# A first mixer with early modulation tiles in places of their own, and experts whose gate and up projections share a tile

## The diff under test

The early `w_mod` chunks leave the weight ring: each half chunk has a place of its own, in the order 0, 2, 1, 3 (first half of the columns of shift and scale first). Tokens and context have separate semaphores, and the context's normalization moves behind the first `q` projection. The `mod_sums` for chunk 4 move ahead of `v`, and 8 and 9 are parted. The router's operands are loaded early, its shift row is worked out during the last unit of the scan, and its logits are taken as 16 x 256 and transposed. Gate and up of an expert are loaded side by side into tiles of 4 x 512 columns, with two transfers for each tile.

```diff
@@ order of the weights
+MOD_FIRST = (0, 2, 1, 3)
+MOD_SUMS = ((4,), (5,), (6,), (7,), (8,), (9,))
-    for c in range(4):
-        mod(c)
     cols(wi, 0, 4)
...
         if n < 20:
-            expert("moe_w_gate", n, 8, 256)
-            expert("moe_w_up", n, 8, 256)
+            for half in range(2):
+                expert(("moe_w_gate", "moe_w_up"), n, 4 * half, 4, 512)
         if n:
-            expert("moe_w_down", n - 1, 2, 1024)
+            expert(("moe_w_down",), n - 1, 0, 2, 1024)
@@ places
+        MFIRST = [r[:, :] for r in raw[0:3]] + [ar(o, 2048) for o in (0, 10240, 6144, 8192, 4096)]
+        HXX = ar(14336, 512)
@@ SyncE: the queue of transfers
+                if moe <= i < base["ret", 0]:
+                    for h, part in enumerate(src):
+                        w = nn // len(src)
+                        sp.dma_start(to[:, :, w * h:w * h + w], part).then_inc(s_ld[place[i]], 16)
...
-            for i in range(NR):
-                load(i)
+            load_first(0)
+            load_first(1)
             for i in range(2):
                 sp.dma_start(X[i], I["x"][0, 128 * i:128 * i + 128, :]).then_inc(*xin())
+            load_first(2)
+            load_first(3)
+            load(0)
+            load(1)
             for i in range(2):
-                sp.dma_start(XC[i], I["ctx"][0, 128 * i:128 * i + 128, :]).then_inc(*xin())
-            for i in range(NR, 13):
+                sp.dma_start(XC[i], I["ctx"][0, 128 * i:128 * i + 128, :]).then_inc(*cin())
+            load_mod(0)
+            load(2)
+            load_mod(1)
+            load_mod(2)
+            load(3)
+            sp.dma_start(CST[:, 128:], I["consts"][:, 128:C_END]).then_inc(*consts())
+            load_mod(3)
+            for i in range(4, 6):
                 load(i)
-            load_mod(0)
-            load_mod(1)
...
                 if i == moe + NR + 2:
-                    sp.wait_ge(*xr.at("x", "hg", 0))
-                    sp.dma_start(RW, I["router_w"].rearrange("(k p) e -> p k e", p=128)).then_inc(*router())
...
-                    sp.dma_start(ar(8576, 776), I["consts"][:, C_MOE:C_MOE + 776]).then_inc(*router())
@@ TensorE: the first mixer
                 columns(0)
                 mod_rows(0)
-                pe.wait_ge(*xin.all(4))
-                norm("hg_x", X, late=True)
-                rms_rows("hg_x")
-                mod_rows(1)
-                mod_cols(0)
-                norm("hg_c", XC, late=True)
-                rms_rows("hg_c")
-                mod_rows(2)
-                mod_cols(1)
                 pe.wait_ge(*rows.all(16))
                 for k in range(1, 5):
                     columns(k)
+                mod_rows(1)
+                pe.wait_ge(*xin.all(2))
+                norm("hg_x", X, late=True)
+                rms_rows("hg_x")
+                mod_cols(0)
+                mod_cols(1)
+                mod_rows(2)
                 mod_rows(3)
                 mod_cols(2)
                 mod_cols(3)
                 for j in range(4):
                     proj_b(("q", j), H16, 256, "hg_x" if j == 0 else None)
-                pe.wait_ge(*vlo.at("n", "hg_c", 2))
-                pe.wait_ge(*plo.at("n", "hg_c", 3))
+                    if j == 0:
+                        pe.wait_ge(*cin.all(2))
+                        norm("hg_c", XC, late=True, apart=SIDE)
+                        rms_rows("hg_c")
+                pe.wait_ge(*consts.all(1))
+                for n in MOD_SUMS[0]:
+                    mod_sums(n)
+                pe.wait_ge(*vlo.at("n", "hg_c", 3))
...
-                        for n in MOD_SUMS[2 * c + half]:
+                        for n in MOD_SUMS[2 * c + half + 1]:
                             mod_sums(n)
@@ TensorE: the experts
-                    for k in range(8):
-                        x = mm3(bank[ps][:, 256 * up:256 * up + 256], hh[:, k, :], hl[:, k, :], w[0][:, k, :], w[1][:, k, :],
-                                k == 0, k == 7)
+                    for k in range(4):
+                        q = 4 * half + k
+                        x = mm3(bank[ps][:, :], hh[:, q, :], hl[:, q, :], w[0][:, k, :], w[1][:, k, :], q == 0, q == 7)
...
-                pe.wait_ge(*router.all(4))
-                for k in range(8):
-                    x = pe.matmul(bank[7][:, 32:48], sh2[:, k:k + 1].to_broadcast([128, 128]), rw[:, k, :], start=k == 0,
-                                  stop=k == 7)
                 pe.wait_ge(*vec.at("rws"))
                 for k in range(8):
                     if k % 2 == 0:
                         pe.wait_ge(*(aps if k < 4 else vps).at("ft", "moe", k // 2))
-                    for i in range(2):
-                        x = pe.matmul(bank[7][:, 16 * i:16 * i + 16], FT[:, k, 128 * i:128 * i + 128], rws[:, k, :],
-                                      start=k == 0 and i == 0, stop=k == 7, skip_group_check=True)
+                    x = pe.matmul(bank[7][0:16, 0:256], rw[:, k, :], FT[:, k, :], start=k == 0, stop=k == 7)
                 x.then_inc(*mm("router"))
-                mod_late(5)
+                mod_late(1)
+                pe.wait_ge(*aps.at("logits"))
+                for i in range(2):
+                    x = pe.transpose(bank[7][:, 256 + 16 * i:272 + 16 * i], LGT[:, 128 * i:128 * i + 128], ident[0:16, 0:16])
+                x.then_inc(*trn("logits"))
+                mod_late(6)
@@ ScalarE: the first mixer
-                for c in range(4):
-                    take(2)
...
+                mod_out(0)
+                ac.wait_ge(*xin.all(2))
+                sum_squares(X, "hg_x")
+                rstd("hg_x")
+                mod_out(1)
+                split(0)
+                mod_out(2)
+                normed(0)
+                normed(1)
+                split(1)
+                mod_out(3)
+                normed(2)
+                normed(3)
+                ac.wait_ge(*cin.all(2))
+                sum_squares(XC, "hg_c", 4)
+                rstd("hg_c")
+                split(2)
+                products(0)
+                products(1)
```

More of the change, by code:

```diff
@@ L243, in build @@
         s_ld = [sem(f"raw{i}_landed") for i in range(NR + 2)]
+        s_modf = [sem(f"mod_first{i}_landed") for i in range(8)]
         first, rows, xin, consts = (Landed(sem(n)) for n in ("first_landed", "rows_landed", "x_landed", "consts_landed"))
+        cin = Landed(sem("ctx_landed"))
         gateb, router, fgl = (Landed(sem(n)) for n in ("gate_landed", "router_landed", "final_g_landed"))
@@ L273, in build @@
         twice = lambda ap: ap.rearrange("p (m n) -> p m n", m=1).to_broadcast([128, 2, 256])
-        items, base, whole = weights(I)
-        split_items = [i for i in range(len(items)) if i not in whole]
-        turn_of = {i: n for n, i in enumerate(split_items)}
+        items, base = weights(I)
+        parts_of = lambda i: 2 if base["moe"] <= i < base["ret", 0] and items[i][1] == 4 else 1
         place, held, had, turns, newest = [], [], [], list(range(NR)), {}
@@ L292, in build @@
             newest[turns[-1]] = i
[L293 to L301, removed]
+            had.append(sum(parts_of(j) for j in range(i + 1) if place[j] == turns[-1]))
         wlow = lambda i: wlv.at("w", i)
@@ L375, in build @@
         CW, cwt = SM[:, 18:38], SM[:, 38:46]
-        rw, rws = (t.rearrange("p (k e) -> p k e", k=8) for t in (RW, z(448, 128)))
+        rw = RW.rearrange("p (k e) -> p k e", k=8)
+        LGT = ar(9600, 256)[0:16, :]
         AG = [ar(9472 + 512 * i, 256) for i in range(2)]
@@ L511, in quiet, with load_first @@
                 sp.wait_ge(*xr.at("x", stage, 3))
+            def load_first(j):
+                for half in range(2):
+                    w = I["w_mod"][0][512 * half:512 * half + 512, 512 * MOD_FIRST[j]:512 * MOD_FIRST[j] + 512]
+                    sp.dma_start(MFIRST[2 * j + half].rearrange("p (k n) -> p k n", k=4),
+                                 w.rearrange("(k p) n -> p k n", p=128)).then_inc(s_modf[2 * j + half], 16)
             sp.dma_start(CST[:, C_ID:C_ID + 128], I["consts"][:, C_ID:C_ID + 128]).then_inc(*first())
@@ L527, in sync_program @@
+            sp.dma_start(RW, I["router_w"].rearrange("(k p) e -> p k e", p=128)).then_inc(*router())
+            sp.dma_start(RB, I["router_b"].rearrange("(o e) -> o e", o=1).to_broadcast([128, 16])).then_inc(*router())
+            sp.wait_ge(*trn.at("mod_cols", MOD_FIRST[2]))
             sp.dma_start(G1B[:, :], bm[0:1, 2048:3072].to_broadcast([128, 1024])).then_inc(*gateb())
[L528 to L531, removed]
+            for i in range(6, len(items)):
+                if i in (6, 8, 9, 10):
+                    n = 4 if i == 6 else 2 * i - 10
@@ L534, in sync_program @@
                 if i == moe + 2:
+                    sp.wait_ge(*mm.at("hg_sums", 3))
+                    sp.dma_start(ar(8576, 776), I["consts"][:, C_MOE:C_MOE + 776]).then_inc(*router())
                     for n in range(12, 16):
@@ L574, in take @@
                 nk = items[i][1]
```

(142 more changed lines are left out.)

145 lines of the change are left out of this document (65 added, 80 removed).

## What the kernel has to compute

```python
mod = silu(c) @ w_mod + b_mod            # w_mod: 1024 x 6144, 24 MB; mod_c the same for c_ctx
sh1, sc1, g1, sh2, sc2, g2 = split(mod, 6)
h_lat = rms_norm(x, norm1_g) * (1 + sc1) + sh1
h_ctx = rms_norm(ctx, norm1_g) * (1 + csc1) + csh1
q, v, zf, zb, g = split(h @ hg_w_in, 5)  # for h_lat and h_ctx; 1024 x 5120
...                                      # chunked scans in both directions
x = x + g1 * (y @ hg_w_out)
h2 = rms_norm(x, norm2_g) * (1 + sc2) + sh2
s = sigmoid(h2 @ router_w)               # 1024 x 16
...                                      # best group, two experts in it, weights
y += combine[:, e] * ((silu(h2 @ w_gate[e]) * (h2 @ w_up[e])) @ w_down[e])
x = x + g2 * y
```

## Where the time went without the edit

| what | value |
| --- | --- |
| time, median of 3 runs (lowest to highest) | 2075.4 us (2072.37 to 2078.18) |
| the profiled execution's own time | 2074.48 us |
| its span in the profile | 2072.8 us |
| granted TensorE clock over the span | 0.977 of full speed |
| TensorE matmul busy (PE) | 1958.0 us, 94% |
| VectorE busy (DVE) | 1321.5 us, 64% |
| ScalarE busy (ACT) | 1077.4 us, 52% |
| GpSimd busy (POOL) | 89.5 us, 4% |
| moved from and to memory | 355.43 MB, mean 171 GB/s |

### One profiled run, no edit

How to read it: one execution, slowest core, us unless ns; L and a number is a source line. 1 busy time by engine, 2 the same in 40 slices (tenths; PEclk the granted TensorE clock), 3 DMA queues, 4 the chain that set the end, 5 groups by cost and what they waited for, 6 DMA issues and landing times.

```text
span 2072.8 us, 27188 instructions
## 1 busy us (share of the span) xinstructions
PE 1958.0 (94%) x11265; PEld 1675.9 (81%) x11265; DVE 1321.5 (64%) x1663; ACT 1077.4 (52%) x1339; POOL 89.5 (4%) x42
## 2 busy tenths in 40 slices
PE   7799989999989999999988999999999999999998
PEld 2678888699979888888877788897788888888886
DVE  1547774578886466666697656647665675567564
ACT  2657664477764355544535544546544454555443
POOL 0390000000000000000000000000000000000000
PEclk9899999999999999999999999999999999999999
DMA  6781115398964535555530465552355555345552
GB/s 231 249 301 45 61 61 190 120 348 294 311 229 162 181 125 165 181 188 180 168 125 21 142 203 184 186 178 67 102 191 195 195 171 179 126 163 172 194 195 79
DMA packets 230052, 355.43 MB, mean 171 GB/s; under 512 B 7057, under 2 KB 179882, under 8 KB 229674
## 3 DMA queue, kind: packets, MB, share of 16 engines
q1 hardware_dynamic: 229378, 353.47, 50.9%
q10 hardware_dynamic: 552, 0.22, 0.0%
HBM read 352.62 MB, written 1.05 MB: 171 GB/s over the span
## 4 chain that ended last, share of the span: by engine, by line
PE 83%; DVE 8%; ACT 4%; DMA 2%; issue 1%; POOL 1%; SPq 0%; ACTq 0%; DVEq 0%; POOLq 0%
PE bank L582 12%; PE bank L583 12%; PE bank L584 12%; PE bank L618 12%; PE bank L599 5%; PE bank L600 5%; PE bank L601 5%; PE bank L616 5%; DVE wlo L1784 2%; PE bank L1126 2%; ACT whi L1269 1%; DVE ARENA L2403 1%; DMA raw<-in_hg_w_in 1%; PE bank L682 1%; ACT ARENA L1280 1%
## 5 line engine op out<-in xcount | busy, mean ns | idle before, releaser
L1784 DVE TENSOR_TENSOR wlo<-raw,whi 128x2048 fp32r<-128x2048 f32 x282 | 656.7, 2334 | 263.6 <-ACT whi L1269 263.2
L1269 ACT CAST whi<-raw 128x2048 fp32r<-128x2048 f32 x282 | 536.1, 1907 | 138.6 <-PE bank L584 118.6
L618 PE MATMUL bank<-HH,whi 128*128 128x512 f32 x1024 | 366.7, 398 | 4.7 <-DVE HH L1831 4.7
L582 PE MATMUL bank<-whi,YH 128*128 128x512 f32 x816 | 320.3, 393 | 7.0 <-DVE YL L2447 5.6
L599 PE MATMUL bank<-HH,whi 128*128 128x256 f32 (+1 forms) x1024 | 314.2, 307 | 10.5 <-DVE HL L2000 5.4
L583 PE MATMUL bank<-wlo,YH 128*128 128x512 f32 x816 | 319.4, 391 | 0.0
L584 PE MATMUL bank<-whi,YL 128*128 128x512 f32 x816 | 319.3, 391 | 0.0
L600 PE MATMUL bank<-HL,whi 128*128 128x256 f32 (+1 forms) x1024 | 306.6, 299 | 0.0
L601 PE MATMUL bank<-HH,wlo 128*128 128x256 f32 (+1 forms) x1024 | 306.3, 299 | 0.0
L616 PE MATMUL bank<-HH,wlo 128*128 128x256 f32 x896 | 252.0, 281 | 0.0
L618 PEld LDWEIGHTS bank<-HH,whi 128*128 128x128 f32 x1024 | 192.9, 189 | 48.5 <-issue 3.7
(11 more groups left out here) (372 smaller groups left out, 2354.1 us busy)
## 6 DMA issues: line engine op xcount, KB each, us to landing
raw<-in_ffn_w SPq DMA_DIRECT2D x128, 1024.0 KB, 5.3
raw<-in_ret_w_in SPq DMA_DIRECT2D x48, 1024.0 KB, 5.2
raw<-in_hg_w_in SPq DMA_DIRECT2D x20, 1024.0 KB, 5.5
ARENA<-in_w_mod SPq DMA_DIRECT2D x16, 1024.0 KB, 7.5
raw<-in_ret_w_out SPq DMA_DIRECT2D x16, 1024.0 KB, 4.9
raw<-in_moe_w_gate SPq DMA_DIRECT2D x13, 1024.0 KB, 7.4
raw<-in_moe_w_up SPq DMA_DIRECT2D x13, 1024.0 KB, 6.8
raw<-in_moe_w_down SPq DMA_DIRECT2D x12, 1024.0 KB, 8.0
```

Source lines behind the costliest of these rows:

```text
L582: pe.matmul(ps, lh, rh, start=start, stop=False)
L618: x = pe.matmul(bank[bs[m]][:, :], w[0][:, k, c], HW[:, k, :], start=k == 0, stop=k == 7, skip_group_check=True)
L1269: ac.copy(whi[n % NS][:, :], raw[place[i]][:, :]).then_inc(*whi_("w", i))
L1784: ve.tensor_tensor(wlo[n % NS][:, :], raw[place[i]][:, :], f32(whi[n % NS][:, :]), SUB).then_inc(*wlv("w", i))
```

## A guess before measuring

The start was taken as bound by transfers and their order, the router by a transfer and short matmuls, the experts by busy TensorE with transfers near peak; 8 + 7 + 3 = 18 us gave 2057 us, range 2043 to 2070.

## Timing with the edit

Change in run time: -1.2%.

The kernel after takes 2050.55 us (median of 4 runs, 2049.77 to 2051.38), the kernel before 2075.22 us (4 runs); the ratio is 0.9881, with a 95% interval from 0.9864 to 0.9898. The profiled execution of after has a span of 2048.4 us, 24.4 less than before's 2072.8.

A forecast was written before the change was run, and what follows sets the result against it.

The forecast's parts named there:

- The start, forecast at 8 us: Program start to end of z: early chunks stream without waiting, first q near 48 us; 8 of 12 us kept.
- The router, forecast at 8 less 1: Router: 6.19 us transfer off the path, 6.56 us matmuls replaced by 5 us work; 8, less 1 for shift row.
- The experts, forecast at 3: Experts: halving the matmul count saves some 6 us of issue in all; transfers may hold half, so 3.
- The 0.3 us of issue saved for each block: Experts: halving the matmul count saves about 0.3 us of issue per block, some 6 us in all.
- transfers near their peak may hold half of it: Experts: transfers at 310 GB/s, near their peak, may hold half of some 6 us saved, so 3.
- The other side: Start and experts: late casts delay products, GpSimd, v and z; smaller transfers starve experts; 2085 us, chance of slower 0.06.
- Its first link: Start: ScalarE's in-order casts, waiting for late tiles, hold the products back; no size of its own.
- The other layers should stay as they are: Outside the first block: only three stretches of that block are touched, other layers unchanged; no size given.

## Looking back

### Why the prediction was right in direction and too small

The forecast was 2057 us, 18 us less; measured are 2050.55 us, 24.7 less.

**Main cause.** The change is faster above all since the first mixer starts earlier: the first q matmul moves from 60.16 to 44.69 us, and the lead is still 15.4 us at the first mixer's output, of 27.7 us at the experts' last output. With three things of the start put back together (loads three half chunks at a time, chunks in the order 0, 1, 2, 3, tokens and context waited for ahead of the second chunk) the kernel took 2064.1 us and the lead at the first mixer's output fell to 1.0 us. Put back singly they made the first state product of the scan 5.1, 6.8 and 4.6 us later, so the order of TensorE's work (the second and third) has the larger part and the held loads the smaller.

**The start, forecast at 8 us, brought 15.4.** This is the term that was mis-sized most, in two steps.

The first step is the transfers. The prediction let the start's 10 MB end near 43 us, at the 258 GB/s of a busy stretch of the kernel before, and so put the first q near 48. That rate was of a queue that itself waited for buffers: in that stretch the next loads were issued at 102.7 us, when an addition of GpSimd that freed their place had just ended. GpSimd's line and that of the queue (SPq), both of the kernel before:

```profile
101.43 1.27 POOL L2598 TENSOR_TENSOR ARENA<-ARENA 128x512 f32<-128x512 f32 x1
```

```profile
102.72 0.92 SPq L507 DMA_DIRECT2D ARENA<-in_w_mod  x2
```

Left to run, the queue moved 379 GB/s between 20 and 60 us, ScalarE cast the first weight tile at 36.0 us, and the first q came at 44.7. The Trainium skill, "DMA: Bandwidth & Descriptors", section "Bandwidth", gives 341 GB/s for one transfer of 1 MB and 425 for 16 MB, both issued by GpSimd; this trace's 379, of a queue issued by SyncE, lies between. Nor was the start a matter of transfers in the main: with the loads held three at a time the chunks were multiplied just as early (done by 43.2 us against 43.6), and only 5.1 us of the scan's lead were lost, through weight tiles that landed later and held ScalarE's in-order program. The larger part was TensorE's own order: before, it waited 3.8 us for the context, 2.3 for the scale of the tokens' rows and 5.4 for the low part of the first q's operand, 11.5 us against 0.2, and 2.6 us of work for the context stood ahead of the first q.

The second step is what of it remains. Of the 12 us by which the first q was forecast to start earlier, the prediction kept only 8 at the end of z, since the same bytes, the context and GpSimd's sums were still to come. All of the lead was kept: 15.5 us at the first q, 15.8 at the scan. The context's normalization did become a new wait (TensorE 6 us idle between 60 and 80 us), but the stalls of before went in exchange: a wait of 6.7 us for GpSimd's sums, which ended at 102.8 us, is gone.

**The router, forecast at 8 less 1, brought 7.4** (33.80 to 26.44 us from the first addition to x to the first expert matmul). The sum came out, but not by its terms, so that the hit is in part luck. The transfer of the router's operands was counted with all of its 6.19 us, yet TensorE waited for only 2.79 of them, and a new wait took their place that the prediction did not have: ScalarE stands 8.7 us before the cast of an expert tile that lands at 349.3 us, ahead of its copies for the router, and TensorE waits 2.10 us for these. From x to the first matmul of the router it took 8.96 us before and takes 8.28 now, so taking the transfer off the path gave back 0.7 us net. The shift row's product left the place and gave 1.9, eight wide matmuls in place of sixteen short ones (the rows count each twice) gave 2.95 (6.56 to 3.61 us), and the work behind them, with the copy and the transposes, 1.8 (16.35 to 14.55). Part of the last two is TensorE's clock, which was not foreseen either: from 371.3 to 377.9 us, while the short matmuls ran, the granted clock was 0.52 before; in the kernel after it is 1.00 there. With the operands loaded late again and the shift row worked out behind them the stretch took 35.2 us and the kernel 2057.4. Neither the transfer nor ScalarE's wait was tried by itself.

**The experts, forecast at 3, brought 4.9** (214.35 to 209.42 us). The 0.3 us of issue saved for each block, which no row showed ahead of the runs, were right: with gate and up apart the 20 blocks take 193.57 us from first to last, together 187.87. The step "transfers near their peak may hold half of it" failed: transfers had room (358 GB/s in a stretch of 20 us from 400 us on, against the 310 that the prediction took to be near the peak), and TensorE stayed busy for 49.13 of the 50 us from 450 on. The half tiles bring something else that the forecast lacked: TensorE can begin when half of its operand is ready. With gate and up apart it began 2.85 us later, then had half its clock for 6 us, and the kernel took 2060.5 us, 9.9 more than the kernel after.

**The other side,** late tiles and GpSimd's sums that starve v, z and the experts, did not come. Its first link exists in small: with the loads held three at a time TensorE waited 3.3 us for a copy that stood behind ScalarE's cast of a late tile.

**What stays open.** "The other layers should stay as they are" is not quite borne out: 3.3 of the 27.7 us are lost again behind the experts, in code that the change doesn't touch. From the last addition of the experts' output to the end the profile of before has 1464.2 us, that of after 1467.5, and those of the six experiments 1465.9 to 1467.1. Counted from that addition, TensorE is in step in the two traces for 222 us; after is 1.2 us behind at 405, 2.2 at 872 and 2.3 at the last matmul, and the last 1.0 comes behind that. TensorE's waits of over half a us between 15 and 883 us are the same in both within 0.3 us each, so none of these is the cause. With one profile of before it can be its own scatter; no run was made for it.

### What to carry to other kernels

At the start of a program look at what the matrix engine does while it waits: work whose operands have landed should stand ahead of work that waits, and a product that completes part of a result (here half of shift and scale) ahead of one that only completes the other half. A transfer rate taken from a stretch in which the queue waits for buffers is no limit; before using it as one, ask what the queue waited for. A transfer on the chain of waits costs what the engine behind it waits for (2.79 of 6.19 us at the router), not its length. A wait of the matrix engine can be paid twice, once in its length and once in the clock behind it (2.85 us and 2.4 us at the experts' entry).

### What the runs showed of the hardware

VectorE's scaling of 128 x 256 (line 2031, the rows of tokens and context) takes 0.40 us on the median; beside GpSimd's additions one took 4.68 us. The view of that line, and GpSimd's timeline, both of the kernel after:

```profile
L2031 DVE TENSOR_SCALAR ARENA<-ARENA,SM x16: 399/404/4682, 33.7 to 67.9; 128x256 f32<-128x256 f32 x16
```

```profile
58.11 4.62 POOL L2654 TENSOR_TENSOR ARENA<-ARENA 128x2048 f32<-128x2048 f32 x1 [8.84 <-ACT ARENA L1365]
62.81 2.38 POOL L2656 TENSOR_TENSOR ARENA<-ARENA 128x1024 f32<-128x1024 f32 x1
```

The three figures are the least, the median and the most, in ns. The longest is as long as GpSimd's first addition, which began just ahead of it; eight such operations took 10.03 us here and 2.67 in the kernel before, where GpSimd was silent. The Trainium skill, "SBUF — State Buffer", section "Who interferes with whom", says that the two engines share a pair of ports, that a `tensor_scalar` can need it, and that whoever comes first holds it for its whole instruction; the trace agrees, with 4.68 us against 4.62. In the chain of waits these eight operations stand ahead of TensorE's new wait of 6.0 us between 60 and 80 us.

The granted clock fell to half (1.2 GHz) in the stretch behind one in which TensorE was busy for 0.56 of 3 us, and to a mean of 0.79 over a stretch behind one with 1.68 of 6. The shift row's sixteen matmuls (128 x 16) took 1.93 us at a granted clock of 1.00 and 3.57 at 0.50.
